# Modulation rows in four 32-column tiles, summed on chip by selecting products

### Which function is being tuned?

```python
for layer in range(DEPTH_2):
    w_mod, b_mod = mods[layer]
    shift_l, scale_l, gate_l = jnp.split(jax.nn.silu(c) @ w_mod + b_mod, 3, axis=-1)
    shift_c, scale_c, gate_c = jnp.split(jax.nn.silu(c_ctx) @ w_mod + b_mod, 3, axis=-1)
    u_lat = rmsnorm_2(h_lat, norms[layer]) * (1 + scale_l[:, None]) + shift_l[:, None]
    u_ctx = rmsnorm_2(h_ctx, norms[layer]) * (1 + scale_c) + shift_c
    ...
    h_lat = h_lat + gate_l[:, None] * y_lat
    if need_ctx:
        h_ctx = h_ctx + gate_c * y_ctx
```

### Which lines change?

The two silu vectors are stored padded to 32 columns (30 of them zero). The four row blocks of a chunk go to four 32-column tiles of TensorE, which write PSUM partitions 0 to 31, 32 to 63, 64 to 95 and 96 to 127 of one bank, where before all four accumulated in rows 0 and 1. VectorE copies all 128 partitions. A product with a selecting matrix `sel`, built from the identity at the start, then adds the four tiles: with the copied block as the stationary operand it gives 128 columns of shift or scale as a column, and with `sel` as the stationary operand it gives the gate on every partition. VectorE adds the bias. The writes to memory and the reads back are gone. The order of the chunks of the modulation changes, the gates' bias lands in the row buffer itself, layer 1 has its own columns of shift and gain, and the last four chunks move from ahead of the transposes that feed the output projection of layer 0 to behind that projection.

```diff
-    sel2 = sb("sel2", [2, 2 * P])
+    sel = sb("sel", [P, 2, P])
...
-    csilu = sb("csilu", [P, KT, 2])
-    modrow = sb("modrow", [2, 512])
-    mod_shift, mod_gain = sb("mod_shift", [P, KT, 2]), sb("mod_gain", [P, KT, 2])
-    mod_sum = sb("mod_sum", [P, 32])
+    csilu = sb("csilu", [P, KT, 32])
+    modpart = sb("modpart", [P, 512])
+    mod_shift, mod_gain = sb("mod_shift", [P, 2, KT, 2]), sb("mod_gain", [P, 2, KT, 2])
     g_tm = sb("g_tm", [P, 4, 16])
     glog, gb, ga_, gem = (sb(n, [P, 4, 2, 4]) for n in ("glog", "gb", "ga_", "gem"))
     psum = Banks(ctx.enter_context(nc.psum_tensor("banks", [P, 8, BANK], F32)))
-    mod_dram = [nc.dram_tensor(f"mod_rows{i}", (2, 3 * D), F32).ap() for i in range(2)]
...
-    MODS = [(layer, c) for layer in range(2) for c in range(6)]
+    MODS = [(0, 0), (0, 1), (0, 2), (0, 3), (1, 0), (1, 1), (0, 4), (0, 5), (1, 2), (1, 3), (1, 4), (1, 5)]
...
     chunk_tm("out00", "l0_w_out", 0, 512)
+    chunk_tm("out01", "l0_w_out", 512, 1024)
     chunk_mods(4)
-    chunk_tm("out01", "l0_w_out", 512, 1024)
...
     def flush_rows():
 
         while rows_due:
-            do("modrow", rows_due.pop(0))
+            do("modpart", rows_due.pop(0))
...
     project("pg0")
     project("pg1")
-    flush_rows()
-    do("mod_read", 0)
     mods(4)
     do("resid", "ple")
-    do("mod_columns", 0)
     flush_rows()
     do("gates_read", 0)
     mods(4)
     do("rstd", "u0")
     do("turn", "u0")
-    do("gates", 0)
+    flush_rows()
     project("cq")
...
     project("z00")
     project("z01")
-    mods(4)
     for i in all4:
         do("turn1", "cat00", i)
         do("turn1", "cat01", i)
-    flush_rows()
-    do("mod_read", 1)
     project("out00")
     project("out01")
-    do("mod_columns", 1)
-    flush_rows()
     do("gates_read", 1)
     do("rstd", "u1")
+    mods(4)
     do("turn", "u1")
-    do("gates", 1)
+    flush_rows()
     for name in ("gqk.0", "gqk.1", "gv", "ga"):
...
         def mod(at):
+
             k0 = 4 * (at % 2)
             if k0 == 0:
-                bank("mod", ("M", at // 2), (dv_modrow, at // 2))
+                bank("mod", ("M", at // 2), (dv_modpart, at // 2))
                 pe.wait_ge(ac_misc, "csilu")
             ps, name = psum.at("M", at // 2), ("mod", at)
             pe.wait_ge(landed[number[name] % LAND], name)
             w = raw(name)
-            for k in range(4):
-                m = t.matmul(ps[0:2, :], csilu[:, k0 + k, :], w[:, k, :], start=(k0 + k == 0), stop=(k0 + k == 7))
+            for j in range(4):
+                m = t.matmul(ps[32 * j:32 * j + 32, :], csilu[:, k0 + j, :], w[:, j, :], start=(k0 == 0), stop=(k0 == 4))
             m.then_inc(*pe_mod.tick(name))
+
+        def modpart_(at):
+            layer, c = MODS[at]
+            pe.wait_ge(dv_modpart, at)
+            if c < 4:
+                ps = bank("turn", ("C", at), (dv_mod, "columns", at))
+                for j in range(4):
+                    products(pe_small, ("columns", at, j), [(ps[:, 2 * j:2 * j + 2], modpart[:, j * P:(j + 1) * P], sel[:, :, 0])])
+            else:
+                for r in ((0, 1), (1,))[layer]:
+                    ps = bank("gemm", ("G", at, r), (dv_mod, "gate", layer, r, c - 4))
+                    products(pe_small, ("gate", layer, r, c - 4), [(ps, sel[:, r, :], modpart[:, :])])
...
-        def mod_columns(layer):
-            ps = bank("turn", ("C", layer), (dv_mod, "sum", layer))
-            pe.wait_ge(mod_back, layer, 1)
-            t.transpose(ps[:, 0:32], rtmp[0:32, 0, :], sq[0:32, 0:32]).then_inc(*pe_small.tick("columns", layer))
-
-        def gates(layer):
-            rows = flat(probsT[0:2, 1:3, :])
-            for r in ((0, 1), (1,))[layer]:
-                for c in range(2):
-                    ps = bank("gemm", ("G", layer, r, c), (dv_mod, "gate", layer, r, c))
-                    pe.wait_ge(gates_back, layer)
-                    pe.wait_ge(sel2_in)
-                    products(pe_small, ("gate", layer, r, c), [(ps, sel2[:, r * P:(r + 1) * P], half(rows, c))])
...
         def start():
             v.memset(minus_half[:, :], -0.5).then_inc(*dv_const.tick("minus_half"))
             v.memset(one_col[:, :], 1.0).then_inc(*dv_const.tick("one"))
+            v.memset(csilu[:, :, :], 0.0).then_inc(*dv_const.tick("zero"))
             dv.wait_ge(cols_in)
+
+        def tables():
+
+            dv.wait_ge(sq_in)
+            v.tensor_reduce(mod_gain[:, 0, 0, :], ident.rearrange("p (j r) -> p r j", j=4)[:, 0:2, :], AX_X, ALU.add).then_inc(*dv_const.tick("rows"))
+            dv.wait_ge(dv_const, "rows")
+            v.tensor_copy(sel[:, :, :], bc(mod_gain[:, 0, 0, :], P)).then_inc(*dv_const.tick("sel"))
...
             if name in SHIFTED:
-                dv.wait_ge(dv_mod, "gain", int(name[1]))
+                dv.wait_ge(dv_mod, "gain", int(name[1]), 3)
...
-        def modrow_(at):
+        def modpart_(at):
+            layer, c = MODS[at]
             dv.wait_ge(pe_mod, ("mod", 2 * at + 1))
             if at:
-                dv.wait_ge(mod_stored, at - 1)
-            v.tensor_copy(modrow[:, :], psum.at("M", at)[0:2, :]).then_inc(*dv_modrow.tick(at))
+                last_layer, last_c = MODS[at - 1]
+                dv.wait_ge(pe_small, *(("columns", at - 1, 3) if last_c < 4 else ("gate", last_layer, 1, last_c - 4)))
+            v.tensor_copy(modpart[:, :], psum.at("M", at)).then_inc(*dv_modpart.tick(at))
+            if c < 4:
+                blocks_ = slice(4 * (c % 2), 4 * (c % 2) + 4)
+                ps = psum.at("C", at)[:, 0:8].rearrange("p (j r) -> p j r", j=4)
+                to = (mod_shift if c < 2 else mod_gain)[:, layer, blocks_, :]
+                dv.wait_ge(pe_small, "columns", at, 3)
+                v.tensor_tensor(to, ps, bc(col(f"l{layer}_b_mod", 4 * c, 4), 2), ALU.add).then_inc(*dv_mod.tick("columns", at))
+                if c >= 2:
+                    dv.wait_ge(dv_mod, "columns", at)
+                    v.scalar_tensor_tensor(to, to, 1.0, bc(col(f"l{layer}_norm", 4 * (c % 2), 4), 2), ALU.add, ALU.mult).then_inc(*dv_mod.tick("gain", layer, c))
+            else:
+                for r in ((0, 1), (1,))[layer]:
+                    h_ = half(rowbuf[:, r, :], c - 4)
+                    dv.wait_ge(b_gate_in[r], layer)
+                    dv.wait_ge(pe_small, "gate", layer, r, c - 4)
+                    v.tensor_tensor(h_, psum.at("G", at, r), h_, ALU.add).then_inc(*dv_mod.tick("gate", layer, r, c - 4))
...
-        def mod_columns(layer):
-            sums_ = mod_sum[:, :].rearrange("p (r c j) -> p c j r", r=2, c=2)
-            dv.wait_ge(pe_small, "columns", layer)
-            v.tensor_copy(mod_sum[:, :], psum.at("C", layer)[:, 0:32]).then_inc(*dv_mod.tick("sum", layer))
-            dv.wait_ge(dv_mod, "sum", layer)
-            if layer:
-                dv.wait_ge(ac_xT, "u0", 3, 4)
-            v.tensor_tensor(mod_shift[:, :, :], sums_[:, 0], bc(col(f"l{layer}_b_mod", 0, 8), 2), ALU.add).then_inc(*dv_mod.tick("shift", layer))
-            v.tensor_tensor(mod_gain[:, :, :], sums_[:, 1], bc(col(f"l{layer}_b_mod", 8, 8), 2), ALU.add).then_inc(*dv_mod.tick("scale", layer))
-            dv.wait_ge(dv_mod, "scale", layer)
-            v.tensor_scalar(mod_gain[:, :, :], mod_gain[:, :, :], 1.0, None, ALU.add).then_inc(*dv_mod.tick("one", layer))
-            dv.wait_ge(dv_mod, "one", layer)
-            v.tensor_tensor(mod_gain[:, :, :], mod_gain[:, :, :], bc(col(f"l{layer}_norm"), 2), ALU.mult).then_inc(*dv_mod.tick("gain", layer))
-
-        def gates(layer):
-            bg = flat(probs[:, 2:4, :])
-            dv.wait_ge(b_gate_in, layer)
-            for r in ((0, 1), (1,))[layer]:
-                for c in range(2):
-                    dv.wait_ge(pe_small, "gate", layer, r, c)
-                    v.tensor_tensor(half(rowbuf[:, r, :], c), psum.at("G", layer, r, c), half(bg, c), ALU.add).then_inc(*dv_mod.tick("gate", layer, r, c))
...
+            ac.wait_ge(dv_const, "zero")
+            a.activation(csilu[:, :, 0:2], col("c").rearrange("p (k r) -> p k r", r=2), ACT.Silu).then_inc(*ac_misc.tick("csilu"))
...
-                    ac.wait_ge(dv_mod, "gate", 0, 1, 1)
...
-        def modrow_(at):
-            layer, c = MODS[at]
-            gp.wait_ge(dv_modrow, at)
-            g.dma_start(mod_dram[layer][:, 512 * c:512 * c + 512], modrow[:, :]).then_inc(*mod_stored.tick(at))
...
-        def mod_read(layer):
-            src = mod_dram[layer][:, 0:2 * D].rearrange("r (j q) -> r j q", q=P)
-            gp.wait_ge(mod_stored, 6 * layer + 3)
+        def gates_read(layer):
+
+            for r in ((0, 1), (1,))[layer]:
+                if layer:
+                    gp.wait_ge(dv_out, "P", "out01", 3)
+                else:
+                    gp.wait_ge(dv_out, "P", "pg1", 1)
+                    gp.wait_ge(dv_resid, "ple", 1, "scaled")
```

(57 more changed lines are left out.)

### What did one profiled run look like?

The page is one execution under the profiler, slowest core; times in us unless marked ns, Lnnn a source line. Parts: engine busy times, 40 slices in busy tenths (PEclk is TensorE's granted clock), DMA queues, the critical chain, the costliest instruction groups (busy, mean ns, idle before and its releaser), DMA issues.

```text
span 1307.9 us, 13381 instructions
## 1 busy us (share of the span) xinstructions
PE 1129.5 (86%) x5466; PEld 857.3 (66%) x5466; DVE 568.6 (43%) x854; ACT 437.0 (33%) x695; POOL 187.3 (14%) x207
## 2 busy tenths in 40 slices
PE   4889998999997979868999976997969858898987
PEld 4866557888884617535787644882847548886765
DVE  3754443444445433124546545342343215444543
ACT  4243433434443423234522222231143241122332
POOL 2500112000001230220000000030240006300001
PEclk8985999999998897899998977998978865698988
DMA  8740154555453581222013300135131300033020
GB/s 295 243 161 1 63 172 142 182 179 182 161 193 122 178 278 33 69 64 97 1 33 97 118 12 1 42 104 177 53 95 39 122 1 1 30 132 97 2 96 33
DMA packets 82625, 134.00 MB, mean 102 GB/s; under 512 B 3761, under 2 KB 41475, under 8 KB 82308
## 3 DMA queue, kind: packets, MB, share of 16 engines
q1 hardware_dynamic: 79520, 120.54, 28.1%
q0 software_dynamic: 2032, 8.08, 1.9%
q10 hardware_dynamic: 1012, 4.53, 1.0%
HBM read 132.04 MB, written 1.10 MB: 102 GB/s over the span
## 4 chain that ended last, share of the span: by engine, by line
PE 69%; issue 10%; DVE 8%; ACT 7%; POOL 3%; DMA 3%; POOLq 0%; DVEq 0%; ACTq 0%
PE banks L801 31%; PE banks L750 17%; PE banks L873 7%; PE banks L846 5%; PE banks L858 4%; DVE w_lo L1067 3%; ACT w_hi L1515 3%; PE banks L826 3%; DMA wraw<-in_l_w_mod 2%; PE banks L765 1%; ACT probs L1524 1%; ACT uT_hi L1586 1%; PE banks L908 1%; POOL arena L1929 1%; DVE presplit L1093 1%
## 5 line engine op out<-in xcount | busy, mean ns | idle before, releaser
L1067 DVE TENSOR_TENSOR w_lo<-wraw,w_hi 128x2048 fp32r<-128x2048 f32 (+3 forms) x89 | 213.2, 2397 | 261.3 <-ACT w_hi L1515 261.2
L1515 ACT CAST w_hi<-wraw 128x2048 fp32r<-128x2048 f32 (+3 forms) x89 | 166.3, 1870 | 288.5 <-PE banks L801 239.1
L801 PE MATMUL banks<-w_hi,uT_hi 128*128 128x512 f32 (+3 forms) x480 | 186.1, 388 | 3.2 <-DVE uT_lo L1072 2.2
L801 PE MATMUL banks<-w_lo,uT_hi 128*128 128x512 f32 (+3 forms) x480 | 184.5, 384 | 0.0
L801 PE MATMUL banks<-w_hi,uT_lo 128*128 128x512 f32 (+3 forms) x480 | 184.3, 384 | 0.0
L750 PE MATMUL banks<-arena 64*128 64x128 f32 (+8 forms) x552 | 160.6, 487 | 22.8 <-DVE arena L1440 6.1
L750 PEld LDWEIGHTS banks<-arena 64*128 64x128 f32 (+3 forms) x552 | 96.3, 273 | 52.5 <-issue 19.8
L801 PEld LDWEIGHTS banks<-w_hi,uT_hi 128*128 128x128 f32 x480 | 93.2, 194 | 22.2 <-issue 2.1
L801 PEld LDWEIGHTS banks<-w_lo,uT_hi 128*128 128x128 f32 x480 | 93.0, 194 | 16.1
L801 PEld LDWEIGHTS banks<-w_hi,uT_lo 128*128 128x128 f32 x480 | 92.7, 193 | 16.5
L801 PE MATMUL banks<-uT_hi,w_hi 128*128 128x256 f32 (+1 forms) x272 | 92.8, 341 | 10.7 <-DVE w_lo L1067 10.7
(11 more groups left out here) (229 smaller groups left out, 1605.9 us busy)
## 6 DMA issues: line engine op xcount, KB each, us to landing
wraw<-in_l_w_in SPq DMA_DIRECT2D x26, 1024.0 KB, 5.2
wraw<-in_l_w_mod SPq DMA_DIRECT2D x24, 1024.0 KB, 5.2
wraw<-in_w_up SPq DMA_DIRECT2D x16, 1024.0 KB, 5.4
wraw<-in_w_down SPq DMA_DIRECT2D x16, 1024.0 KB, 5.0
wraw<-in_w_in SPq DMA_DIRECT2D x9, 1024.0 KB, 11.3
wraw<-in_l_w_out SPq DMA_DIRECT2D x8, 1024.0 KB, 5.1
wraw<-in_w_o SPq DMA_DIRECT2D x4, 1024.0 KB, 5.1
wraw<-in_w_ple_gate SPq DMA_DIRECT2D x4, 1024.0 KB, 5.4
```

The lines of the kernel that those rows point to most:

```text
L801: m = t.matmul(ps[:, 0:p["nt"]], l, r, start=(K + j == 0), stop=(kc == len(p["chunks"]) - 1 and k == kn - 1 and j == 2))
L1067: v.tensor_tensor(lo, raw(name), hi.bitcast(F32), ALU.subtract).then_inc(*dv_rest.tick(name))
L1515: a.copy(halves(name)[0], raw(name)).then_inc(*ac_round.tick(name))
```

### What were the times without the change?

| | before |
|---|---|
| median of 3 runs | 1309.41 us (1307.49 to 1310.54) |
| the profiled execution | 1309.25 us |
| its span | 1307.9 us |
| TensorE matmul, busy | 1129.5 us, 86% |
| VectorE / ScalarE / GpSimd, busy | 568.6 / 437.0 / 187.3 us |
| modulation matmuls (L846), busy | 88.6 us, 192 records |
| moved by DMA | 134.00 MB, mean 102 GB/s |
| mean granted TensorE clock | 0.887 of full speed |

### Faster or slower?

The kernel needs nearly the same time, 0.44% more.

The changed kernel is slower: 1316.55 us median of 11 runs (1311.41 to 1319.34), beside 1310.71 us for the kernel before (11 runs, 1307.49 to 1312.10). The ratio is 1.0044, 95% interval 1.0030 to 1.0058. The profiled execution took 1319.34 us, its span is 1318.0 us, so the two profiles lie 10.1 us apart where the medians lie 5.8 us apart. Single microseconds of the comparison are therefore this execution's own.

A forecast was written before the change was run, and what follows sets the result against it. TensorE was taken to bound the kernel where the change acts, but not all the time. 36 us back, against 16 us of column sums and 3 us of gate copies, gave -17 us: 1292 us, range 1276 to 1314.

The forecast's parts named there:

- 17 us gain that was forecast: Whole kernel: 36 us back, less 16 us for column sums and 3 us for the gates' copies, -17 us.
- Do four 32-column tiles stream at once?: Modulation matmuls on TensorE, some 84 us together: if four tiles really stream at once, a quarter, 21 us, is left.
- 63 us less work for TensorE: Modulation matmuls: 63 us of some 84 us leave the engine; only part of that comes back as time.
- That is 36 us: Chunk places: 17 us at the moved stretch, 4 at the eight chunks, 5 each at two groups, 5 at three others.
- The step moves ... into the 9.26 us in which TensorE waited for xn.: Last chunks go behind the output projection, into TensorE's wait before 971.83; 17 us counted from the stretch 886.26 to 904.93.
- 2.8 us for each of eight column sums ... of which I put 16 us on the path.: New chain of VectorE copy (0.67 us), eight short products (1.94 us) and addition: 22 us, 16 us on the path.
- The gates' copies add 3 us.: VectorE's copies for the gates: 3 us added to the time.
- The clock: Idle TensorE comes back at a lower clock; given no term in the sum, left in the range.

### Why was the prediction wrong?

The forecast was 1292 us, faster, with a range up to 1314; the time is 1316.55 us, slower.

**Main cause.** Side-by-side tiles do speed the modulation up, and the time they free (17.5 us, by the run with the row blocks one after the other) is more than taken back by two waits in program order that came with them: the sums on chip, for which TensorE stands still while VectorE copies, and two weight casts that slid ahead of the scaling of the next layer's input. With five of the sums moved behind the first matmuls of the next step the kernel took 1305.05 us (11.5 less), with the casts moved 1309.63 us (6.9 less), with both 1297.51 us (19.0 less, and 0.90% faster than the kernel before, interval 0.75 to 1.05%). These two carry the whole loss of 5.8 us and 12 to 13 us of the 17 us gain that was forecast.

**Do four 32-column tiles stream at once?** Right. Sixteen records, two chunks, took 7.03 us and take 1.92, both at full clock, a factor of 3.7. The forecast of 63 us less work for TensorE came out at 53.9 (34.7 us left, not 21), since 11 of the 24 chunks ran at the low clock, at 1.9 us each instead of about 1. With the same blocks one after the other in one tile the kernel took 1334.06 us, 17.5 more. The Trainium skill, "TensorEngine Tiling (Array Packing)", section Theoretical Speedup, gives up to 4x for a dimension of 32 or less. The trace is near that.

**"That is 36 us"**, the sum of what comes back at the places of the chunks. Right: 38.0 us when the same matmuls of both traces are paired. 18.7 of it is the stretch around the four moved chunks, forecast 17, and 5.1 at each of the two groups that other work followed at once, forecast 5.

**"The step moves ... into the 9.26 us in which TensorE waited for xn."** This step failed. The last four chunks of the modulation were moved behind layer 0's output projection, where TensorE had waited 9.26 us for `xn`, the scaled input of layer 1, and their new place was counted as free. TensorE's wait was there, and the last of the four chunks was done at 967.1; but the list also moved what hangs on a chunk. Each used chunk frees a slot, and the cast of the weights that land in that slot is listed at once, for ScalarE and VectorE, ahead of the transposes. ScalarE waited for these weights until 971.15, cast two chunks, and scaled the first tile at 975.95, 12.6 us after the statistics (963.4). The transposes began at 977.24, and the place cost 9.1 us instead of nothing. A gap of one engine was filled without asking what the other engines' programs get in the same place. Taking the chunks out of their old place also uncovered 4.3 us ahead of layer 0's output projection, where VectorE and ScalarE make weight halves first, which the chunks' matmuls had covered; this is read from the two traces.

**"2.8 us for each of eight column sums ... of which I put 16 us on the path."** Nearly right: each column sum is VectorE's copy of a block, TensorE's eight short products and VectorE's addition, and the six that do not lie within the group of eight chunks cost 17.7 us, counted from the end of the transposes to the next step (2.7, 5.1 for two, 4.5, 2.0, 3.4).

**"The gates' copies add 3 us."** Mis-sized: 9.6 us, 4.8 at each of the two places where the gates are made, counted as the column sums are. The term counted the copies and forgot what the products did before. They had their rows from memory and ran beside VectorE's last work on the transposes (496.16 to 503.35); now they cannot start before VectorE has finished it and copied, and those of the second block wait for the first block's additions (the same place runs from 508.19 to 516.22, when the projection starts). No run isolated this term; it is read from the two traces.

**The clock**, "which I leave in the range". It deserved a term, though its size stays open. The engine that finished early stood idle, and the next stretch ran for the most part at the lower of its two levels, 1.2 GHz. From 184 to 211 us the kernel before was busy for 20.38 us and was granted 0.94 of full speed; from 185 to 217 us, the same steps, the changed one was busy for 18.44 us and was granted 0.63. The Trainium skill, "TensorE: Matmul & The Clock Gate", Part 1, says the gate passes its pulses by how busy the engine has recently been, and both stretches agree. With the four row blocks in one tile the mean clock was 0.879 to 0.883 in four runs, with the tiles side by side 0.856 to 0.864 in eleven. What this costs in time no run isolated. The output projection of block 1 took 2.2 us more for the same matmuls, and all such lags outside the places named sum to about 8 us (10.15 in all, less -38.0 at the chunks, 27.3 of sums, 4.3, 9.1 and a start 0.3 us earlier). Not all of it is the clock's: nearly all of the 8 us arise ahead of the moved chunks' old place, and in the trace of the kernel with the casts moved, whose steps are the same up to there, the same remainder is 4.3 us. So 3.5 us of it are a difference between two executions of the same steps, and the profiled one, of 1319.34 us, is the longest of its eleven.

The terms of the changed kernel's profile are then -38.0 + 27.3 + 9.1 + 4.3 + 8 - 0.3, about +10 us, where the medians lie 5.8 us apart; the forecast had -36 + 19. The sums were the larger loss that could be taken away, but they stood in the forecast at 16 us; what the forecast missed is the new place of the four chunks (9.1 us for nothing), the gates (6.6 us more), the uncovered 4.3 us and the lags put down here to the clock (at most 8 us).

### What carries over to other kernels?

Before a step is moved into the gap of one engine, list what it releases, and where those things then stand in the programs of the other engines: two casts that wait for weights ahead of an urgent scaling held TensorE 10.2 us longer here, more than the gap of 9.26 us was long. A result that one engine must copy before another can go on should be asked for only after the next block of independent work has been issued; here that was worth 11.5 us for five blocks. When a filler gets four times faster beside waits that it covered, count only what is left when those waits end: 17.5 us of 45.9 here, between the kernel with one tile and the one with four.

### What did the runs show of the hardware?

Plain float32 matmuls of 128 rows by 32 columns, aimed at the four column groups with four different moving operands, overlap nearly fully: 1.92 us for the 16 records that took 7.03 us in two columns and 7.05 us in one tile of 32. Padding the stationary operand from 2 to 32 columns cost the matmuls nothing: the median is 592 ns a record with 2 columns in the kernel before and with 32 in the kernel with one tile.

A chunk of 1 MB then takes TensorE 1.06 us (1.93 at the low clock), and chunks at full rate come 2.7 to 3.0 us apart (their matmuls start at 484.46, 487.12 and 490.13), with 315 GB/s moved in the stretch from 463 to 492 us. The last three chunks of the group of eight wait for DMA (0.71 to 1.08 us each), as do others of it, and 3.3 us is all that nearly four times faster matmuls gave there.
